# Four of the eight products of a merge gate moved from the prompt's attention into the linear attention

### Which function is being tuned?

```python
h = rmsnorm(x, g_attn)
(q_a, kv_cmp, kv_slc, kv_win, gate_a, q_b, k_b, v_b, r_b, lr_b, merge) = jnp.split(h @ w_in, SPLIT_IDX, axis=-1)
# o_a: three softmax branches (compressed, selected, window), gated;  o_b: chunked linear attention
g_ma, g_mb = jnp.split(merge, 2, axis=-1)
mix = jax.nn.sigmoid(g_ma) * (o_a @ w_pa) + jax.nn.sigmoid(g_mb) * (o_b @ w_pb)
x = x + mix @ w_out
# then the feed-forward network with a short convolution, h2 @ w_up and @ w_down
```

### What does the change do?

Of the eight gate products, `ga0` to `ga3` stay in the units, now one behind units 7, 15, 23 and 31. `ga4` to `ga7` go into the linear attention: ahead of `att`, ahead of `up`, ahead of `o8` and ahead of the outputs (this one from pool `S`). The mixer's products move back: `pa0` and `pa1` behind `up`, `pa2` to `pa4` behind the outputs, `pa5` to `pa7` behind the first two norm means. The sigmoid is taken in two halves, the second between ScalarE's copies of `o0` and `o1`. VectorE's copies and multiplications follow PE's order.

```diff
 def side_steps():
...
     units = QT * HEADS
-    for j in range(units):
-        for m in range(j * KC // units, (j + 1) * KC // units):
-            at["u", j] = (f"ga{m}",)
+    for m in range(0, 4):
+        at["u", units * (m + 1) // 4 - 1] = (f"ga{m}",)
+    for m in range(4, KC):
+        at["l", m] = (f"ga{m}",)
...
-                pe.wait_ge(*S.at(pe, "at_ready", 1))
-                first_mixer(0)
-                first_mixer(1)
+                side(("l", 4))
                 for t in range(5):
...
-                first_mixer(2)
-
-
+                side(("l", 5))
                 for t in range(4):
                     for c in range(2):
...
-                first_mixer(3)
+                pe.wait_ge(*S.at(pe, "at_ready", 1))
+                first_mixer(0)
+                first_mixer(1)
                 pe.wait_ge(*S.at(pe, "qke_ready", 1))
...
-                first_mixer(4)
+                side(("l", 6))
                 pe.wait_ge(*S.at(pe, "kdb", 1))
...
-                first_mixer(5)
+                side(("l", 7), "S")
                 pe.wait_ge(*S.drained(pe, "att3"))
...
-                first_mixer(6)
+                first_mixer(2)
+                first_mixer(3)
...
+                first_mixer(4)
                 out_norm(0)
                 out_norm(1)
+                first_mixer(5)
+                first_mixer(6)
                 first_mixer(7)
...
-                act.wait_ge(*S.drained(act, f"ga{KC - 2}"))
-                act.wait_ge(*S.drained(act, f"ga{KC - 1}"))
-                run(gaT[:, :, :], gaT[:, :, :], ACT.Sigmoid).then_inc(*S.inc(act, "merge_gate"))
+                act.wait_ge(*S.drained(act, "ga2"))
+                act.wait_ge(*S.drained(act, "ga3"))
+                run(gaT[:, 0:4, :], gaT[:, 0:4, :], ACT.Sigmoid).then_inc(*S.inc(act, "merge_gate"))
...
+                    if t == 0:
+                        for m in range(4, KC):
+                            act.wait_ge(*S.drained(act, f"ga{m}"))
+                        run(gaT[:, 4:KC, :], gaT[:, 4:KC, :], ACT.Sigmoid).then_inc(*S.inc(act, "merge_gate"))
...
-                    dv.wait_ge(*S.at(dv, "merge_gate", 1))
+                    dv.wait_ge(*S.at(dv, "merge_gate", 1 + m // 4))
```

More of the change, by code:

```diff
@@ L2309, in _ @@
                 last.then_inc(*S.inc(dv, "qke_ready"))
-                gate_mixer(0)
+                side_copy(("l", 4))
                 for t in range(4):
@@ L2319, in _ @@
                    bc(gmask_s[0:NS, :].unsqueeze(1).unsqueeze(1), [NS, 2, 2, NS]), ALU.mult).then_inc(*S.drain(dv, "att4"))
-                gate_mixer(1)
-                gate_mixer(2)
+                side_copy(("l", 5))
                 for i in range(8):
@@ L2332, in _ @@
                 tt(kdb[0:NS, :, :], bc(kdm[0:NS, 4, :].unsqueeze(1), [NS, NB, 256]), bc(batch_hot[0:NS, :].unsqueeze(2), [NS, NB, 256]), ALU.mult).then_inc(*S.inc(dv, "kdb"))
-                gate_mixer(3)
-                gate_mixer(4)
+                gate_mixer(0)
+                gate_mixer(1)
+                side_copy(("l", 6))
                 dv.wait_ge(*S.filled(dv, "o8s"))
@@ L2348, in _ @@
                 dv.nop().then_inc(*S.inc(dv, "gla_states"))
-                gate_mixer(5)
-                gate_mixer(6)
+                side_copy(("l", 7))
+                for m in range(2, 5):
+                    gate_mixer(m)
                 for h in range(GH):
                     if h == 1:
-                        gate_mixer(7)
+                        for m in range(5, KC):
+                            gate_mixer(m)
                     dv.wait_ge(*S.drained(dv, f"on{h}"))
```

### What does the profiler show before the change?

One profiled execution on the slowest core, in us unless ns is written; L12 is line 12 of the kernel. 1 busy time (PEld: TensorE's weight loads), 2 busy tenths in 40 slices (PEclk: granted clock), 3 DMA queues, 4 the chain that ended last, 5 costly groups with the idle time before them and its releaser, 6 DMA issues.

```text
span 2477.9 us, 30964 instructions
## 1 busy us (share of the span) xinstructions
PE 2400.8 (97%) x13063; PEld 1930.4 (78%) x13063; DVE 808.3 (33%) x1893; ACT 540.0 (22%) x1091; POOL 105.3 (4%) x190
## 2 busy tenths in 40 slices
PE   8999899999999999999999998999999999999999
PEld 7787676668888888888887876866788888888887
DVE  4554335644124212110034543356441131212000
ACT  2253113541011111110013531145210111111000
POOL 4010000001000000000000100000010000000000
PEclk9998999999999999999999989999999999999999
DMA  6554511012222222212373534211122222222222
GB/s 215 183 194 171 218 52 52 19 34 90 85 71 68 68 68 69 82 50 70 76 261 128 208 142 187 69 35 35 37 88 80 76 68 68 69 68 76 62 70 71
DMA packets 186988, 237.55 MB, mean 96 GB/s; under 512 B 38047, under 2 KB 172704, under 8 KB 181984
## 3 DMA queue, kind: packets, MB, share of 16 engines
q1 hardware_dynamic: 175208, 133.11, 18.1%
q0 software_dynamic: 11200, 102.36, 10.9%
q10 hardware_dynamic: 444, 0.12, 0.0%
HBM read 222.76 MB, written 21.11 MB: 98 GB/s over the span
## 4 chain that ended last, share of the span: by engine, by line
PE 89%; DVE 5%; DMA 2%; ACT 2%; issue 1%; DVEq 0%; POOL 0%; SPq 0%; ACTq 0%; POOLq 0%
PE PS L822 50%; PE PS L1428 13%; PE PS L844 5%; PE PS L961 4%; PE PS L870 2%; DVE arena L1780 2%; PE PS L949 2%; DMA arena<-in_cache_kv_slc_dram,idx 2%; PE PS L1195 1%; ACT arena L1459 1%; PE PS L1206 1%; PE PS L441 1%; PE PS L1111 1%; DVE arena L1771 1%; PE PS L1153 1%
## 5 line engine op out<-in xcount | busy, mean ns | idle before, releaser
L822 PE MATMUL PS<-hT,ring 128*128 128x272 f32 x4352 | 1013.8, 395 | 3.2 <-DVE small L2201 3.1
L822 PEld LDWEIGHTS PS<-hT,ring 128*128 128x128 f32 x4352 | 828.2, 191 | 183.2 <-issue 12.9
L1459 ACT ACTIVATE arena<-PS 64x512 f32<-64x512 f32 (+13 forms) x481 | 240.4, 522 | 1243.3 <-PE PS L822 560.1
L1428 PE MATMUL PS<-arena,ring 128*128 128x272 f32 x1408 | 323.9, 393 | 1.9 <-DVEq L2416 1.9
L1428 PEld LDWEIGHTS PS<-arena,ring 128*128 128x128 f32 x1408 | 267.0, 190 | 57.4 <-DVEq L2416 2.7
L1780 DVE COPY arena<-PS 64x512 f32<-64x512 f32 (+4 forms) x201 | 142.7, 710 | 258.3 <-PE PS L949 100.3
L1771 DVE TENSOR_TENSOR arena<-PS,arena 128x544 f32<-128x544 f32 (+3 forms) x124 | 76.0, 624 | 400.7 <-PE PS L822 382.6
L822 PE MATMUL PS<-arena,ring 128*128 128x272 f32 x768 | 177.2, 393 | 3.1 <-DVE arena L1771 3.1
L822 PEld LDWEIGHTS PS<-arena,ring 128*128 128x128 f32 x768 | 145.8, 190 | 33.9 <-DVE arena L1771 4.0
L1777 DVE SCALAR_TENSOR_TENSOR arena<-arena,prm 128x32 f32<-128x32 f32 (+1 forms) x176 | 88.0, 500 | 248.8 <-ACT arena L1459 245.5
L1771 DVE TENSOR_TENSOR xT<-PS,xT 128x544 f32<-128x544 f32 x32 | 23.2, 725 | 388.6 <-PE PS L1428 305.7
(11 more groups left out here) (304 smaller groups left out, 1671.8 us busy)
## 6 DMA issues: line engine op xcount, KB each, us to landing
ring<-in_w_up_dram SPq DMA_DIRECT2D x88, 512.0 KB, 4.5
ring<-in_w_in_dram SPq DMA_DIRECT2D x68, 512.0 KB, 4.8
ring<-in_w_down_dram SPq DMA_DIRECT2D x32, 384.0 KB, 3.7
ring<-in_w_down_dram SPq DMA_DIRECT2D x32, 320.0 KB, 4.4
arena<-in_state_kv_win_dram POOLq DMA_DIRECT2D x4, 2048.0 KB, 15.7
ring<-in_w_out_dram SPq DMA_DIRECT2D x16, 512.0 KB, 4.1
out_dram<-in_state_kv_win_dram POOLq DMA_DIRECT2D x2, 4064.0 KB, 23.6
ring<-in_w_in_dram SPq DMA_DIRECT2D x16, 256.0 KB, 5.0
```

What stands on the lines that cost most here:

```text
L822: mm = pe.matmul(PS[0:m, b + a, 0:HALF], weight(k), rhs(k)[:, HALF * a:HALF * a + HALF], start=(k == 0), stop=(k == nk - 1))
L1428: mm = pe.matmul(PS[:, b + a, 0:HALF], w[:, k, :], aT[:, 11 * half + k, HALF * a:HALF * a + HALF], start=(half == 0 and k == 0), stop=(hal ...
L1459: return nc.scalar.activation(out, in_, func, **kw)
```

### What were the times without the change?

| | us |
|---|---|
| median of 3 runs | 2481.9 (2475.68 to 2482.9) |
| the profiled execution, device time | 2479.64 |
| its span, first to last instruction | 2477.9 |
| PE busy | 2400.8 (97%) |
| PE's weight loads busy | 1930.4 (78%) |
| VectorE busy | 808.3 (33%) |
| ScalarE busy | 540.0 (22%) |

### What was expected?

TensorE (PE), 97% busy, was taken to bound the kernel. Linear attention +30.0 and gaps -3.0, +0.5, -4.7, -6.8 made +16.0 us a layer, +32.0 in all: 2479.6 + 32.0 = 2512 us, range 2495 to 2524.

### What happened to the run time?

The kernel now needs 1.2% more time.

The changed kernel takes **2507.93 us** (median of 4 runs, 2505.69 to 2512.58) against 2480.71 of the kernel before beside it: ratio 1.0116, 95% interval 1.0100 to 1.0132, that is 27.2 us slower. Forecast were 2512 us and +32.0. The mean granted clock of its span of 2504.0 us is 0.974, and 0.980 before.

A forecast was written before the change was run, and what follows sets the result against it.

The forecast's parts named there:

- gap 1: Units 4 to 7, product behind unit 3 removed, clock staying low: -3.0 us a layer, bounds -9 and -1.
- gap 2: Units 12 to 15: 4.3 us of idle PE behind the logarithm, then lower clock: +0.5 us, bounds -1.5 and +2.3.
- gap 3: Units 20 to 23, with three decay steps on VectorE: -4.7 us a layer, bounds -7.5 and -1.
- gap 4: Units 28 to 31, with estimated waits of 1.2 us: -6.8 us a layer, bounds -7.5 and -6.
- rival A: Units: the clock does not fall or comes back by itself; +8.0 us a layer, 2496 us, chance 0.19.
- the 1.7 us for that product's slow part: Gap 1's kept product: 1.7 us added because its first part was expected to run still at the lower clock.
- the zero: Linear attention: waits and clock falls there set at 0 beyond the +30.0 us for four moved products.
- bounds of -4.8 and +2: Linear attention: limits in us around the 0 set there, -4.8 if both clock falls go.
- B: Linear attention's two clock falls go, units lose nothing: -4.8 us a layer, 2470 us, chance 0.06.
- C: Work moves from one covered place to another, both stretches keep their density: 2480 us, chance 0.06.
- D: Linear attention grows by a new wait, or clock falls in gap 3: +6 us a layer, 2524 us, chance 0.09.
- the three that it named: Forecast wrong if no PE wait behind the logarithm, low clock ends before kept product, or linear attention grows clearly under 30.

The follow-up runs named there:

- the one experiment: The changed kernel with the gate product behind unit 3 put back into the units, three left in the linear attention: 2501.81 us, ratio 1.0079.
- the other: The kernel before, all eight gate products in the units, the one behind unit 3 moved behind unit 7's: median 2484.73 us, 0.34% slower.

### Why was the prediction right, and where its steps missed?

The direction, the size and the place were right: the products moved are worth their length in the linear attention, and the units give back less than that. By the prediction's own terms, gap 1 from the place of the removed product to unit 8 and the others from each kept product's start to the next (before, after the fence of PE's rows above, and the same points in the second layer):

| us a layer | forecast | first layer | second layer |
|---|---|---|---|
| units 0 to 3, ahead of it | 0 | -1.2 | +2.0 |
| gap 1, units 4 to 7 | -3.0 | -8.7 | -5.1 |
| gap 2, to the product behind 15 | +0.5 | -1.5 | -1.5 |
| gap 3, to 23 | -4.7 | -4.7 | -4.7 |
| gap 4, to 31 | -6.8 | -7.2 | -7.2 |
| up to the linear attention | 0 | -0.1 | -0.1 |
| linear attention | +30.0 | +29.1 | +31.9 |
| sum | +16.0 | +5.7 | +15.3 |

Gap 1 of the second layer is read from these rows, before and after:

```profile
1623.23 9.82 PE L822 MATMUL PS<-hT,ring 128*128 128x272 f32 x32
...
1647.62 0.70 PE L1195 MATMUL PS<-kv_kT,qT 64*128 64x256 f32 x4
```

```profile
1636.02 2.18 PE L1216 MATMUL PS<-lrT,gup 104*128 104x272 f32 x4
...
1655.27 0.70 PE L1196 MATMUL PS<-kv_kT,qT 64*128 64x256 f32 x4
```

The two layers make +21.0, between the forecast's +32.0 and rival A's +16; the other 5.1 of the 26.1 lie outside both stretches, in code that the change leaves alone. That these brought the total nearer to the forecast is luck. One piece of it is a clock fall that the profiled execution of before does not have at that place:

```profile
1338.50:1345.00 6.50, 6.50 (x33) 5.61 (x33) 1.58 (x4) 2.13 (x5) 0.00 (x0) 0.53 0.45 153
```

- *Gap 1* is the term that was mis-sized, and by its assumption: "I let the units stay at the lower level until the next one". In the first layer the clock never fell, and the gap gave A's -9 (-8.7). In the second it fell already at 1629.0, in the first units, which cost 2.0 in the row ahead, and stayed low through units 4 to 7, but came back at 1646.06, just ahead of the kept product at 1646.82; so the 1.7 us for that product's slow part did not come. One execution held the forecast's low clock and rival A side by side. Over more executions the product there is worth 3 to 4.6 us a layer more in the units than in the linear attention or behind another product (6.1 by the medians and 9.2 by the ratios in the one experiment, 0.34% or 8.4 in the other, over two layers), that is a gap of -3.0 to -4.6 (7.6 less that), nearer to the forecast than to A.
- *Gap 2*: the idle time of 4.3 us was 4.22, and VectorE's chain behind it was right. The step that failed is "I expect the lower clock again, until the kept product has run for some time". The clock did fall, but it came back while PE still worked on units, ahead of the product: the score at 430.92 took 1.65 us, one of the same shape at 434.53 took 0.92. So the kept product ran at full clock (7.57), and -1.5, the bound for it, came out instead of +0.5.
- *Gaps 3 and 4* were right to 0.4: many short waits for VectorE in the one (0.48, 0.34, 1.07 in the rows), two in the other (0.44 and 0.26).
- *The linear attention* was right in its sum, and the reason holds: gate products stand in for the mixers. The experiment with nothing in their place shows what the zero was made of: 13.8 us are lost without them, and the gate products make that up. The clock's falls stayed, as bounds of -4.8 and +2 had allowed for; they were as long as before in the first layer and some us longer in the second.
- *The rivals.* B fell: the falls in the linear attention remained. C fell: the logarithm was not covered. D did not come as a wait; its clock in gap 3 did not fall. A's condition came true in the first layer's units and in gap 2. For A the prediction read that the clock came back "at once" under dense work; its own rows have the product begin at 398.52 and the clock return at 402.3, well inside it.
- *Its signs of being wrong.* Of the three that it named, one came: the stretch at the lower clock ended before the kept product began, in gap 2 of both layers and in gap 1 of the second. The wait behind the logarithm and the growth of the linear attention came as forecast; the units became shorter by 23.4 and 16.7 us, not by 14.

The prediction weighed a sentence of the Trainium skill (TensorE: Matmul & The Clock Gate, What's actually happening), "For modeling, the ramp penalty is <1% of a typical kernel span", and said that the trace agrees as to size. For the two falls it looked at, yes. Over the whole span the rows say otherwise: 99 us at half speed before and 130 after are up to 50 and 65 us of lost work, 2.0 and 2.6%, and of the change's 26 us up to 15 are of this kind, some 3 of them in the fall at 1338.50, outside the changed stretches.

### What carries over to other kernels?

A long product taken out from among short dependent steps gives back its whole length only where no other engine needs that time. Before one moves it, look on ScalarE's and VectorE's queues for what runs beside it, and ask whether that can move along; here a table of two lines took back most of the loss and, in the kernel before, gave 0.28%. Where a stage's short matmuls run at the lower clock although PE is never idle, count the time at the lower clock beside the waits: of the 26.1 us between the profiled executions new waits make 11.8, and the clock most of the rest.

### What did the runs show of the hardware?

- PE busy throughout and the clock low: the same run of 128x128 and 128x64 matmuls took 20.4 us at 0.50 in one kernel and 10.5 at 1.00 in another, with PE busy for all of either. Directly ahead of the fast run stood a gate product (9.06 us here, since it began at the lower clock; 7.6 at full); directly ahead of the slow one, 8.2 us of other small matmuls, behind two mixer products.
- The clock comes back without a dense product: in the second layer of the changed kernel it did so while PE worked on the last units ahead of the kept product. PE's rows there: a turn takes 0.45 at 1646.06, where it took 0.69 before (at 1632.81, say), and the product begins only at 1646.82.

```profile
1644.91 1.23 PE L1196 MATMUL PS<-kv_kT,qT 64*128 64x256 f32 x4
1646.06 0.45 PE L1207 MATMUL PS<-ident,arena 128*128 128x128 f32 x2
1646.45 0.44 PE L442 MATMUL PS<-arena,kv_kT 128*64 128x128 f32 x4
1646.82 7.60 PE L823 MATMUL PS<-hT,ring 128*128 128x272 f32 x32
```

- The same instructions in the same order fall to the lower clock in one layer, or in one execution, and not in another. What decides it was not found. The spread of the times goes with it: one kernel's runs went from 2478 us at a mean clock of 0.981 to 2499 at 0.971.
